# The first products of a hybrid decoder step take x with the scale alone; the shift's share is added later, and queries and gates move ahead of the recurrent gates

## The diff under test

Of the first eight modulation units the four scale units come first. `hT` is made as x times the scale, without the shift; the recurrent input product and the first two key products run on that. The shift units follow inside the first key product. Two small products (`shift_rows`, `shift_turn`), placed inside the second key product, give what the shift contributes to the four affected output tiles; it is added in the convolution's first step and when the two key tiles leave PSUM. `hT` itself gets the shift in place as the second key product uses it up (`raw_used`), before the first query product. `PROJ` becomes x, k0, k1, q, g, r0, i0, k2, k3, r1, i1, k4, k5; the last four units move into the third key product, `w_x` is loaded in two halves, and `recur` and the sample's steps change places on VectorE.

```diff
...
 NOUT = _at
 
 
-ADA_FIRST = [4, 0, 5, 1, 6, 2, 7, 3]
-ADA = ADA_FIRST + list(range(8, 24))
-NF = len(ADA_FIRST)
-UNITS = [("q", g) for g in range(3)] + [("g", 0)] + [("k", g) for g in range(3)] + [("v", g) for g in range(3)] + [("out", g) for g in range(4)]
+ADA = [4, 5, 6, 7, 0, 1, 2, 3] + list(range(8, 24))
+NSC, NF = 4, 8
+UNITS = [("k", 0)] + [("q", g) for g in range(3)] + [("g", 0), ("k", 1), ("k", 2)] + [("v", g) for g in range(3)] + [("out", g) for g in range(4)]
 UNITS += [("up", 0), ("up", 1)]
 for _g in range(FT // 2):
     UNITS += [("up", p) for p in (2 * _g + 2, 2 * _g + 3) if p < FT] + [("down", _g)]
 UNIT_AT = {u: n for n, u in enumerate(UNITS)}
 
 
-PROJ = [("x", 0), ("x", 1), *(("q", t) for t in range(6)), ("g", 0), ("g", 1),
-        ("k", 0), ("k", 1), ("r", 0), ("i", 0), ("k", 2), ("k", 3), ("r", 1), ("i", 1), ("k", 4), ("k", 5)]
+PROJ = [("x", 0), ("x", 1), ("k", 0), ("k", 1), *(("q", t) for t in range(6)), ("g", 0), ("g", 1), ("r", 0), ("i", 0),
+        ("k", 2), ("k", 3), ("r", 1), ("i", 1), ("k", 4), ("k", 5)]
 PROJ_AT = {p: n for n, p in enumerate(PROJ)}
 HEADS = [("sf"[n % 2], n // 2) for n in range(2 * H)]
 NH = len(HEADS)
...
 NEARLY = 12
 LATE = len(ADA) - NEARLY
 NB = 4
-ADA_IN = {("k", 0): range(NF, NEARLY)}
+ADA_IN = {("k", 0): range(NSC, NF), ("k", 2): range(NF, NEARLY)}
 
 SAMPLE_V = (6, 14, 18)
 FIRST_FILL = 4
...
 
         pages = ada_ring[:].rearrange("p a m -> p (a m)")[:, 0:2 * NPG * W].rearrange("p (a n w) -> p a n w", a=2, w=W)
         page_rows = ada_ring[:].rearrange("p a m -> p (a m)")[:, 0:2 * NPG * W].rearrange("p (a m) -> p a m", a=2)
-        x_w = area_k[:, 2 * 2 * NT:2 * 2 * NT + KT * UC].rearrange("p (k n) -> p k n", k=KT)
+        x_w = area_k[:, 2 * 2 * NT:2 * 2 * NT + KT * UC].rearrange("p (t k n) -> p t k n", t=LT, k=KT)
         kT = area_k[:].rearrange("p (t n) -> p t n", t=2 * WT)
         vals = area_v[:, 0:TT * 2 * W].rearrange("p (t w) -> p t w", t=TT)
         xr, xc, gr = [area_v[:, n * LT * NT:(n + 1) * LT * NT].rearrange("p (t n) -> p t n", t=LT) for n in range(3)]
...
         a_full = [sem("a_full%d" % n) for n in range(NA)]
         late_full = [sem("late_full%d" % n) for n in range(NB)]
         late_mm, late_out, late_tr, late_mod = [sem(n) for n in ("late_mm", "late_out", "late_tr", "late_mod")]
-        x_weights, ada_mm, ada_out, ada_tr = [sem(n) for n in ("x_weights", "ada_mm", "ada_out", "ada_tr")]
+        x_weights = [sem("x_weights%d" % n) for n in range(LT)]
+        ada_mm, ada_out, ada_tr = [sem(n) for n in ("ada_mm", "ada_out", "ada_tr")]
+        wide_ready, out_mm, out_rows, out_tr, out_ready, raw_used, shift_dve, shift_act = [
+            sem(n) for n in ("wide_ready", "out_mm", "out_rows", "out_tr", "out_ready", "raw_used", "shift_dve", "shift_act")]
         smp_mm, smp_out = sem("smp_mm"), sem("smp_out")
         c_sig, c_ready, x_kept, mod_ready = [sem(n) for n in ("c_sig", "c_ready", "x_kept", "mod_ready")]
         h_dve, h_act = sem("h_dve"), sem("h_act")
...
             sp.dma_start(c_in[:], i["c"]).then_inc(c_full, 16)
             ada_load(0)
             sp.dma_start(vec[:], i["vec"]).then_inc(vec_full, 16)
-            ada_load(1)
             for q in range(4):
+                if q < LT:
+                    sp.dma_start(x_w[:, q], i["w_x"][:, q]).then_inc(x_weights[q], 16)
                 sp.dma_start(hT[:, 2 * q:2 * q + 2], i["x"][:, 2 * q:2 * q + 2]).then_inc(x_full[q], 16)
                 if q == 0:
-                    sp.dma_start(x_w, i["w_x"].rearrange("p (k n) -> p k n", k=KT)).then_inc(x_weights, 16)
-                if q < 3:
-                    ada_load(2 * q + 2)
-                    ada_load(2 * q + 3)
-            for n in range(NW):
-                load(n)
-            ada_load(NF)
-            ada_load(NF + 1)
+                    ada_load(1)
+                elif q < 3:
+                    ada_load(q + 1)
             load(UNIT_AT["k", 0])
-            ada_load(NF + 2)
+            for n in range(NSC, NF):
+                ada_load(n)
             sp.dma_start(gate_w[:], i["gate_w"]).then_inc(gate_full, 16)
+            for g in range(3):
+                load(UNIT_AT["q", g])
             sp.dma_start(con[:], i["con"]).then_inc(con_full, 16)
-            load(UNIT_AT["k", 1])
-            load(UNIT_AT["k", 2])
-            ada_load(NF + 3)
+            for n in range(NF, NEARLY - 1):
+                ada_load(n)
+            for kind, g in (("g", 0), ("k", 1), ("k", 2)):
+                load(UNIT_AT[kind, g])
+            ada_load(NEARLY - 1)
             for n in range(UNIT_AT["v", 0], UNIT_AT["up", 0]):
                 load(n)
 
...
                 last = v.tensor_scalar(v_of("b_ada")[:, m:m + KT], v_of("b_ada")[:, m:m + KT], 1.0, None, ALU.add)
             step(last)
             for q in range(4):
-                take_mod(2 * q)
-                take_mod(2 * q + 1)
+                take_mod(q)
                 dve.wait_ge(x_full[q], 16)
                 step(v.tensor_copy(x_own[:, 2 * q:2 * q + 2], hT[:, 2 * q:2 * q + 2, OWN:SMP + 1]))
                 dve.sem_inc(x_kept, 1)
                 k = 2 * q
-                v.tensor_scalar(hT[:, k, 0:SEQ], hT[:, k, 0:SEQ], mod[:, KT + k, 0:1], mod[:, k, 0:1], ALU.mult, ALU.add)
+                v.tensor_scalar(hT[:, k, 0:SEQ], hT[:, k, 0:SEQ], mod[:, KT + k, 0:1], None, ALU.mult)
                 for k in (2 * q, 2 * q + 1):
-                    last = v.tensor_scalar(hT[:, k, SMP:SMP + 1], hT[:, k, SMP:SMP + 1], mod[:, KT + k, 1:2], mod[:, k, 1:2], ALU.mult, ALU.add)
+                    last = v.tensor_scalar(hT[:, k, SMP:SMP + 1], hT[:, k, SMP:SMP + 1], mod[:, KT + k, 1:2], None, ALU.mult)
                 last.then_inc(h_dve, 1)
             v.tensor_scalar(x_own[:], x_own[:], ALPHA, None, ALU.mult)
             step(v.tensor_scalar(decay[:, 0], v_of("lam"), -1.0, None, ALU.mult))
...
             def conv(t):
                 wc = v_of("w_lru_conv")
                 dve.wait_ge(proj_out, PROJ_AT["x", t] + 1)
-                step(v.tensor_tensor(tiles(xr[:, t, 0:SEQ]), tiles(xr[:, t, 0:SEQ]), valid, ALU.mult))
+                v.scalar_tensor_tensor(out=tiles(xr[:, t, 0:SEQ]), in0=tiles(xr[:, t, 0:SEQ]), scalar=shift_out[:, 0, t, 0:1], in1=valid, op0=ALU.add, op1=ALU.mult)
+                step(v.tensor_tensor(xr[:, t, SMP:SMP + 1], xr[:, t, SMP:SMP + 1], shift_out[:, 0, t, 1:2], ALU.add))
                 step(v.tensor_scalar(xc[:, t], xr[:, t], wc[:, 3 * LT + t:3 * LT + t + 1], v_of("b_lru_conv")[:, t:t + 1], ALU.mult, ALU.add))
                 for k in range(3):
                     w, d = wc[:, k * LT + t:k * LT + t + 1], 3 - k
...
                         step(pairs_halves(mix[:, WT:2 * WT, NQ], d_pair[:, 1]))
                         dve.sem_inc(d_done, 1)
 
-            conv(0)
+            def take_shift(j):
+
+                dve.wait_ge(out_tr, j + 1)
+                v.tensor_copy(shift_out[:, j], ps[:, 7, 0:4].rearrange("p (m c) -> p m c", m=2)).then_inc(out_ready, 1)
+                dve.wait_ge(out_ready, j + 1)
+
             for n in ADA_IN["k", 0]:
                 take_mod(n)
+            v.tensor_copy(s_wide[:], mod[:, 0:KT].rearrange("p k (a c) -> p k a c", a=1).to_broadcast([P, KT, 16, 2])).then_inc(wide_ready, 1)
+            take_shift(0)
+            take_shift(1)
+            conv(0)
+            for k in range(KT):
+                dve.wait_ge(*((raw_used, k + 1) if k < KT - 1 else unit_done("k", 0)))
+                if k % 2 == 0:
+                    v.tensor_scalar(hT[:, k, 0:SEQ], hT[:, k, 0:SEQ], mod[:, k, 0:1], None, ALU.add)
+                v.tensor_scalar(hT[:, k, SMP:SMP + 1], hT[:, k, SMP:SMP + 1], mod[:, k, 1:2], None, ALU.add).then_inc(shift_dve, 1)
             conv(1)
+            recur(0)
+            for n in ADA_IN["k", 2]:
+                take_mod(n)
             dve.wait_ge(qb_mm, 1)
             v.tensor_copy(q_bc[:], ps[:, 6:8, 0:W]).then_inc(qb_out, 1)
-            recur(0)
+            recur(1)
             sample(1, 0)
             sample(1, 1)
-            dve.wait_ge(proj_out, PROJ_AT["k", WT - 1] + 1)
             sample(0)
-            recur(1)
             dve.sem_inc(lru_done, 1)
             dve.wait_ge(con_full, 16)
             v.tensor_copy(ident_b[:], ident)
...
 
             for q in range(4):
                 k = 2 * q + 1
-                ada_copy(2 * q)
-                ada_copy(2 * q + 1)
-                act.wait_ge(mod_ready, 2 * q + 2)
+                ada_copy(q)
+                act.wait_ge(mod_ready, q + 1)
                 act.wait_ge(x_kept, q + 1)
-                a.activation(hT[:, k, 0:SEQ], hT[:, k, 0:SEQ], ACT.Identity, scale=mod[:, KT + k, 0:1], bias=mod[:, k, 0:1]).then_inc(h_act, 1)
+                a.activation(hT[:, k, 0:SEQ], hT[:, k, 0:SEQ], ACT.Copy, scale=mod[:, KT + k, 0:1]).then_inc(h_act, 1)
             act.wait_ge(lam_exp, 1)
             step(a.activation(decay[:, 1], decay[:, 1], ACT.Exp))
```

(83 more changed lines are left out.)

## What the kernel has to compute

```python
mod = jax.nn.silu(c) @ w_ada + b_ada
sh1, sc1, g1, sh2, sc2, g2 = [m[:, None, :] for m in jnp.split(mod, 6, axis=-1)]
h = x * (1 + sc1) + sh1
fq, fk, fv, fg, sq, sk, sv, xr, xg = jnp.split(h @ w_in, IN_SPLITS, axis=-1)
...
xc, conv_new = causal_dwconv(xr, conv_prev, w_conv, b_conv)
r = jax.nn.sigmoid((jnp.einsum('btni,nij->btnj', xb, w_r).reshape(B, T, D_LRU) + b_r).astype(jnp.float32))
i = jax.nn.sigmoid((jnp.einsum('btni,nij->btnj', xb, w_i).reshape(B, T, D_LRU) + b_i).astype(jnp.float32))
log_a = LRU_C * r * jax.nn.log_sigmoid(lam.astype(jnp.float32))
a = jnp.exp(log_a)
u = jnp.sqrt(-jnp.expm1(2.0 * log_a)) * i * xc.astype(jnp.float32)
# h = a * h + u along the tokens
```

## Where the time went without the edit

| | before |
|---|---|
| time, median of 3 runs | 525.83 us (525.18 to 549.47) |
| the profiled execution | 524.91 us, span 523.1 us on the slowest core |
| spans of the eight cores | 518.6 to 523.1 us |
| TensorE busy | 486.4 us, 93% of the span |
| VectorE, ScalarE busy | 192.2 us (37%), 129.4 us (25%) |
| HBM read | 87.10 MB |
| chain that ended last | TensorE 88%, DMA 6%, ScalarE 2%, VectorE 2% |

### Profiler output for the unedited kernel

One profiled execution on the slowest core, in us unless ns is written; L12 is line 12 of the kernel. 1 busy time (PEld: TensorE's weight loads), 2 busy tenths in 40 slices (PEclk: granted clock), 3 DMA queues, 4 the chain that ended last, 5 costly groups with the idle time before them and its releaser, 6 DMA issues.

```text
span 523.1 us, 8216 instructions; the slowest of 8 cores (518.6 to 523.1 us)
## 1 busy us (share of the span) xinstructions
PE 486.4 (93%) x3505; PEld 403.9 (77%) x3505; DVE 192.2 (37%) x496; ACT 129.4 (25%) x306; POOL 23.0 (4%) x16
## 2 busy tenths in 40 slices
PE   2599999999999999999999999999979999999991
PEld 1356796666666688888877888887969999999981
DVE  1111510529972000131146776763373112221243
ACT  1111540133170200110125444452032111111122
POOL 2000000137000000000000000000000000000000
PEclk9999999999999999999999999999979999999997
DMA  8999989630090301102009444330717898989902
GB/s 234 327 295 325 343 250 322 197 127 0 0 306 16 112 0 30 51 2 80 1 8 326 179 163 140 118 147 1 249 75 253 297 283 299 296 294 293 301 27 41
DMA packets 13573, 89.02 MB, mean 170 GB/s; under 512 B 1696, under 2 KB 2864, under 8 KB 3296
## 3 DMA queue, kind: packets, MB, share of 16 engines
q1 hardware_dynamic: 12672, 81.32, 47.1%
q0 software_dynamic: 864, 7.17, 4.2%
HBM read 87.10 MB, written 1.38 MB: 169 GB/s over the span
## 4 chain that ended last, share of the span: by engine, by line
PE 88%; DMA 6%; ACT 2%; DVE 2%; SPq 0%; issue 0%; DVEq 0%; ACTq 0%
PE ps L1165 16%; PE ps L1064 16%; PE ps L1308 16%; PE ps L1318 8%; PE ps L1020 5%; PE ps L1140 4%; DMA area_k<-in_w_x 3%; PE ps L1289 3%; PE ps L1066 3%; DMA ada_ring<-in_w_ada 2%; PE ps L1185 2%; PE ps L1233 2%; PE ps L1206 2%; PE ps L1189 2%; PE ps L1002 2%; PE ps L1210 1%
## 5 line engine op out<-in xcount | busy, mean ns | idle before, releaser
L1165 PE MATMUL ps<-ring,area_h 128*128 128x256 f32 (+1 forms) x384 | 86.5, 383 | 1.1 <-ACT area_k L834 1.1
L1308 PE MATMUL ps<-area_k,ring 128*128 128x131 f32 (+1 forms) x704 | 84.2, 280 | 2.9 <-DVE area_k L743 2.9
L1064 PE MATMUL ps<-area_h,ring 128*128 128x342 f32 x288 | 85.4, 453 | 0.1
L1308 PEld LDWEIGHTS ps<-area_k,ring 128*128 128x128 f32 x704 | 82.5, 195 | 3.8 <-issue 3.8
L1165 PEld LDWEIGHTS ps<-ring,area_h 128*128 128x128 f32 x384 | 71.9, 190 | 13.8 <-issue 1.9
L1064 PEld LDWEIGHTS ps<-area_h,ring 128*128 128x128 f32 x288 | 53.8, 189 | 28.9 <-issue 1.6
L1318 PE MATMUL ps<-area_h,ring 128*128 128x129 f32 x352 | 40.9, 275 | 0.0
L1318 PEld LDWEIGHTS ps<-area_h,ring 128*128 128x128 f32 x352 | 40.1, 192 | 0.0
L1020 PE MATMUL ps<-area_h,area_k 128*128 128x342 f32 x96 | 31.9, 485 | 6.2 <-DMA area_k<-in_w_x 5.0
L756 DVE TENSOR_SCALAR area_p<-area_v,vec 128x131 f32<-128x131 f32 x22 | 6.3, 289 | 79.3 <-ACT area_v L965 79.3
L1020 PEld LDWEIGHTS ps<-area_h,area_k 128*128 128x128 f32 x96 | 18.8, 203 | 17.6 <-issue 5.3
(11 more groups left out here) (245 smaller groups left out, 588.0 us busy)
## 6 DMA issues: line engine op xcount, KB each, us to landing
ring<-in_w_up SPq DMA_DIRECT2D x22, 1024.0 KB, 6.7
ada_ring<-in_w_ada SPq DMA_DIRECT2D x12, 1024.0 KB, 12.4
area_h<-in_w_ada SPq DMA_DIRECT2D x12, 1024.0 KB, 6.0
ring<-in_w_down SPq DMA_DIRECT2D x11, 1024.0 KB, 6.6
area_h<-in_x SPq DMA_DIRECT2D x4, 1026.0 KB, 15.3
ring<-in_w_out SPq DMA_DIRECT2D x4, 1024.0 KB, 6.3
ring<-in_w_q SPq DMA_DIRECT2D x3, 1024.0 KB, 18.8
ring<-in_w_k SPq DMA_DIRECT2D x3, 1024.0 KB, 13.4
```

Of the source, the lines that this page charges most:

```text
L1064: last = mm(ps[:, b + c, 0:CH], w[:, k, half:half + P], hT[:, k, c * CH:c * CH + CH], start=k == 0, stop=k == KT - 1)
L1165: last = mm(ps[:, n % 6, 0:v_cols(u)], hT[:, k, t * P:t * P + P], w[:, k], start=k == 0, stop=k == KT - 1)
L1308: last = mm(ps[:, 3 + p % 4, at:at + n], w[:, k, j * P:j * P + P], h2[:, k, first:first + n], start=k == 0, stop=k == KT - 1)
```

## A guess before measuring

TensorE was taken as the bound after its first 17 us or so of gaps; the terms -3 + 3.1 + 3.5 + 5 gave +8.6 us, taken as 7.2, so 533 us, range 526 to 540.

## On the chip

The kernel now needs 2.4% more time.

| | before | after |
|---|---|---|
| time, median | 526.29 us | 539.49 us (538.27 to 539.9) |
| ratio, with 95% interval | 1 | 1.0243 (1.0221 to 1.0265) |
| span of the slowest core | 523.1 us | 537.8 us |
| TensorE busy | 486.4 us | 493.1 us |

The kernel is 2.4% slower, 13.2 us by the medians. (In this table the median of before holds one more run than the 525.83 us known ahead.) In some executions the cores of one die, or of both, show a lower granted clock and take several per cent longer, and the 549.47 us run of before counts as one: the ratios, and the times given further down, leave such executions out.

The account below looks back on a forecast made before the run.

Parts of the forecast that it names:

- Earlier start: Start of TensorE: x products begin at 17 us, not 21.04; less four units only moved, net gain 3 us.
- the 1.4 us that the prediction took off its own sum: Whole kernel: the summed loss of 8.6 us was entered as 7.2, as the start may be earlier.
- Shift products: Second key product on TensorE: two added rows of shift products with their turns cost 3.1 us.
- Queries behind the convolution: First query product: waits 3.5 us for VectorE's eight in-place additions, which start only after its first convolution.
- Wait in the third key product: Third key product: unit's copy stands on ScalarE behind decays and roots, about 5 us more wait on TensorE.

## Afterwards

### Why the direction was right and the size too small

The prediction was 533 us, slower by 7.2 us, with a range of 526 to 540; measured were 539.5 us, 13.2 us slower, half a microsecond inside that range. It held a change within 2% the likeliest (0.71) and gave 0.26 to the loss of over 2% that came. What bounds the kernel was read rightly: TensorE is busy almost without a gap behind the start, so each gap opened in the first 190 us came out at the end. The value products began 13.8 us later, and the end was 13 to 15 us later.

The main cause is one wait and what it does to the clock. In the third key product TensorE needs ScalarE's copy of a modulation unit's row (a unit is 256 of the modulation's columns), and the copy stands on ScalarE behind the decays and the root of the recurrence. TensorE was idle for 5.70 us on the slowest core, and for 5.70 or 5.71 us on the seven others, and then a turn, six key matmuls and a unit ran at half speed (1.01, 3.77 and 1.94 us instead of 0.50, 1.97 and 1.07, 3.2 us more), with the granted clock at 0.50, which is 1.2 of 2.4 GHz, from 122 to 128 us. Together with small remainders this stage lost 9.3 us. With the four units moved one key product further the kernel took 530.6 us instead of 539.5; with the idle time filled by useless matmuls the wait stayed as long, the clock behind it stayed at 1.00 and the kernel took 534.7 us. From the recurrent gates to the value products these two kernels took 71.4 and 77.4 us on every core, where the changed kernel took 80.3 to 80.6. So the two parts of this loss were separated on the chip.

Point by point:

- **Earlier start, forecast -3 us.** The x products were to start at 17 us instead of 21.0. On the slowest core they started at 19.0, because its first x tile landed at 17.25 us and the scaling took until 18.9. The start differs from core to core: 14.9 to 19.0 us, 16.8 in the mean, and 17.9 to 21.0, 19.8 in the mean, before. So 17 us was near the mean core after the change, but it was set against the 21.0 of the core that had started last before. The stage ended 7.85 us sooner on the slowest cores and 8.0 us in the mean of all eight, but 6.3 us of that were four units that are done later. What is left is 1.6 us, or 1.7 in the mean. TensorE's idle time up to the first x product of the slowest core was 16.1 us (8.10 + 0.49 + 7.46) against 15.1 before; the start is 2 us earlier because the second unit and its turn no longer stand ahead of it. This step was over-sized; its own terms (62.4 - 53.5 - 6.3) give 2.6, not 3, and the 1.4 us that the prediction took off its own sum, for a still earlier start, had nothing behind them.
- **Shift products, forecast +3.1 us.** The stage grew by 3.4 us; with the units moved and VectorE's additions put ahead of the convolution, leaving these products out shortened it by 3.3 us, and the kernel took 523.8 and 524.2 us. Right.
- **Queries behind the convolution, forecast +3.5 us.** The first query product was to wait for VectorE, which adds the shift to its input only after the convolution. Measured 3.0 us on the slowest core. With VectorE's additions ahead of the convolution 2.2 us of them went. The mechanism was right; the terms of the forecast, 4.7 us of additions beside 1.8 us of product, give 2.9 us and not the 3.5 that it entered.
- **Wait in the third key product, forecast about 5 us.** The mechanism was right and the wait 5.70 us; the term was mis-sized because it counted the idle time alone. The row that shows the rest was at hand, in the profile before: after 5 us without work the first dozen x matmuls took 5.94 us, the last three dozen 10.61, about 3.5 each. (The granted clock of that stretch reads 1.00, so only the durations tell of it.) The prediction used this for the start and not for the gap that it forecast. With the 3.2 us of slow matmuls the sum of the measured terms is -1.6 + 3.4 + 3.0 + 9.3 = 14.1 us, and the stages between them took 0.3 us less.

The change aimed at an earlier start of the products. Its worth here is small because the start is set by the loads: the first x tile landed at 17.25 us after and at 18.26 us before, on the slowest cores, and after the change the first x product began 1.75 us behind that tile on every core. And its price, the shift products with 3.3 us, is larger than its gain of 1.6: with the units moved and VectorE's additions put ahead, so without the two long waits, the kernel still took 527.9 us, 1.0055 (1.0029 to 1.0082) of the kernel before.

That ScalarE's queue made the wait fits what the Trainium skill states in "TensorE: Matmul & The Clock Gate", section "Architectural detail: the array is 16× 32×32, not 1× 128×128": ScalarE takes its instructions strictly in order. The trace agrees: the row was ready at 114.1 us and was copied at 121.31, right behind the root of the recurrence.

### What to carry to other kernels

Where TensorE is the bound, price a wait on it as the idle time and the slow matmuls behind it: here 5.7 us of idle cost 9 us. When a product moves, follow the small copies that it needs through the queue of the engine that makes them; a copy of 0.37 us behind a chain across two engines cost more than all new work. Work that is only moved from the start to a busy stretch is no gain: count what TensorE idles before and after, not when a stage ends.

### What the runs showed of the hardware

A single gap of 5.7 us in the middle of dense work was enough to halve TensorE's rate for the next 6.7 us of work (1.01 + 3.77 + 1.94 us). A much shorter wait did so on some cores and not on others. Before the first query TensorE waited 1.66 us on core 4 and 1.67 us on core 7, both until 93.8 us. Busy time of the same stretch on the two, kernel after (us, PE busy, weight loads, DVE, ACT, POOL, granted clock, DMA share, GB/s), core 4 first:

```profile
95.00:100.00 5.00, 4.62 (x39) 4.23 (x39) 4.93 (x11) 1.21 (x6) 0.00 (x0) 1.00 0.36 147
95.00:100.00 5.00, 4.81 (x29) 4.62 (x28) 4.93 (x11) 0.60 (x3) 0.00 (x0) 0.66 0.25 105
```

In this execution the clock fell behind that wait on cores 5 and 7 alone, and there the queries and gates took 18.3 and 18.5 us instead of 17.3 to 17.4. With the four units moved one key product further it fell on four cores of eight, the slowest among them (18.4 us). What decides between them no run here shows.

Of the long wait's effect the Trainium skill tells in "TensorE: Matmul & The Clock Gate", section "HAM oscillation — how this bites in real kernels": TensorE waits for data, its clock is cut, and the next burst starts cold. The trace agrees, for a wait for ScalarE's copy, with 3.77 us for six matmuls that take 1.97 with the wait filled.

Two VectorE instructions were several times as long while GpSimd worked on the products over the sample's cached keys. GpSimd worked from 158.94 to 172.74 us on two of them (13.80 us), and VectorE, after:

```profile
160.63 5.55 DVE L468 TENSOR_SCALAR area_v<-area_v,decay 128x1026 f32<-128x1026 f32 x1 [1.85 <-ACT area_v L870]
166.10 7.72 DVE L470 TENSOR_TENSOR area_p<-area_p,area_v 128x1026 f32<-128x1026 f32 x1
```

In the first recurrence, where GpSimd was quiet, the same two took 0.76 and 1.23 us; in the kernel before the first recurrence had the long ones, with GpSimd's products beside it, and the second the short ones. No run here took GpSimd's products away, so that they are the cause is argued from this coincidence. It cost nothing in either place, as TensorE had key products to do meanwhile. The Trainium skill, "SBUF — State Buffer", section "Who interferes with whom", calls this an exclusive lock on a pair of ports that one of the two engines holds for a whole instruction. The trace agrees: the second VectorE instruction ended at 173.82 us, 1.1 us after GpSimd's last product.
